# Pooling maps 0 to 5 in two halves of their columns, through a PSUM bank of their own

## The diff under test

Maps 0 to 5 no longer take a place in the ring. Each is done in two halves of the columns, in two neighbouring slots, in bank 5 by itself; VectorE reads each half with an instruction of its own. Bank 5 also receives the column sums of the layer norm, so maps and sums wait for one another there, and the three parts of the norm start in slots 28, 40 and 44 and no longer in 25, 29 and 33. Maps 6 and 7, in the last slot, stay as they were.

```diff
-        for s in self.slots:
-            if s.kind == "ga" and s.idx in (1, 3, 5):
-                s.map.append(s.idx - 1)
-            if s.kind == "q" and s.idx in (2, 4, 6):
-                s.map.append(s.idx - 1)
-        self.slots[-1].map = [6, 7]
+        at_slot = {(s.kind, s.idx): n for n, s in enumerate(self.slots)}
+        for jb, with_chunk in enumerate([("ga", 1), ("q", 2), ("ga", 3), ("q", 4), ("ga", 5), ("q", 6)]):
+            for h in range(2):
+                self.slots[at_slot[with_chunk] + h].map.append((jb, h))
+        self.slots[-1].map = [(6, 1), (7, 1)]
...
-        for k in range(3):
-            self.slots[25 + 4 * k].part.append(k)
+        for k, n in enumerate((28, 40, 44)):
+            self.slots[n].part.append(k)
             for i in range(4):
-                self.slots[25 + 4 * k + i].root += [(k, 4 * i + m) for m in range(4) if 4 * i + m < NROOT]
+                self.slots[n + i].root += [(k, 4 * i + m) for m in range(4) if 4 * i + m < NROOT]
...
+    map_bank = psum_t[:, 5, :]
     sums_bank = psum_t[:, 5, :].rearrange("p (a b) -> p a b", a=2)
...
-            through += [(p, "map", jb) for jb in s.map if jb < 7]
+            through += [(p, "map", jb) for jb, h in s.map if jb == 6]
...
+    def bank_users(p):
+
+        order = [x for s in p.slots for x in [("map",) + m for m in s.map if m[0] != 6] + [("sum", k) for k in s.part]]
+        return [x for x in order if x[0] == "map" or prev(p) is not None and x[1] < len(stat_parts(prev(p)))]
+
+    def map_cols(p, jb, h):
+        return [(h * p.N // 2, (h + 1) * p.N // 2)] if jb < 6 else splits(p.N)
...
-        def pool_map(p, jb):
+        def pool_map(p, jb, h):
...
             if key in through_no:
                 free_bank(key)
+            elif jb == 7:
+                pe.wait_ge(*score_in[last_sub(p) + (1,)])
+            users = bank_users(p)
+            n = users.index(("map", jb, h)) if ("map", jb, h) in users else 0
+            if n:
+                after_user(p, users[n - 1])
+            elif jb < 6 and no[p]:
+                pe.wait_ge(*b_out[prev(p), 7, 1])
+            for kc in range(2):
+                for a, b in map_cols(p, jb, h):
+                    out = map_bank[:, 0:b - a] if jb < 6 else bank(key)[:, a:b]
+                    mm = pe.matmul(out, lhsT=W[:, kc, (jb % 2) * 128:(jb % 2 + 1) * 128], rhs=diff_tile(p, 2 * pg + kc)[:, a:b],
+                                   start=(kc == 0), stop=(kc == 1))
+            mm.then_inc(*map_mm.up((p, jb, h)))
...
         def sum_up(q, k):
...
             if k == 0:
                 pe.wait_ge(*row_sum[q, DC - 1, 1])
-                pe.wait_ge(*b_out[q, 7])
-            else:
-                pe.wait_ge(*root_step[q, k - 1, 1])
+            after_user(p, users[users.index(("sum", k)) - 1])
...
-        def pool_mix(p, jb):
+        def pool_mix(p, jb, h):
             key = (p, "map", jb)
             dve.wait_ge(*th_done[p, "gp", jb])
-            dve.wait_ge(*map_mm[p, max(jb, 7) if jb >= 6 else jb])
-            dve.scalar_tensor_tensor(out=ab(p, 8 + jb), in0=bank(key)[:, 0:p.N], scalar=HALF[:, p.l, 16 + jb:17 + jb],
-                                     in1=gate_p(p, jb), op0=ALU.mult, op1=ALU.mult).then_inc(*b_out.up((p, jb)))
+            dve.wait_ge(*map_mm[p, 7 if jb == 6 else jb, h])
+            a, b = (h * p.N // 2, (h + 1) * p.N // 2) if jb < 6 else (0, p.N)
+            mixed = map_bank[:, 0:b - a] if jb < 6 else bank(key)[:, 0:p.N]
+            dve.scalar_tensor_tensor(out=ab(p, 8 + jb)[:, a:b], in0=mixed, scalar=HALF[:, p.l, 16 + jb:17 + jb],
+                                     in1=gate_p(p, jb)[:, a:b], op0=ALU.mult, op1=ALU.mult).then_inc(*b_out.up((p, jb, h)))
```

More of the change, by code:

```diff
@@ L390, in build_program @@
     ple_mm = sig("ple_mm", rows)
-    map_mm = sig("map_mm", [(p, jb) for p in passes for jb in range(8)])
+    map_mm = sig("map_mm", [(p,) + m for p, s in slots for m in s.map])
     score_mm = sig("score_mm", of_subs)
@@ L418, in build_program @@
     pool_step = sig("pool_step", [(p, j, k) for p, j in u_order for k in range(pool_steps(p)[j // 2])])
-    b_out = sig("b_out", [(p, jb) for p in passes for jb in range(8)])
+    b_out = sig("b_out", [(p,) + m for p, s in slots for m in s.map])
     edge_in = sig("edge_in", [(p, n, k) for p, n in edges for k in range(2)])
@@ L476, in free_bank @@
             elif kind == "map":
-                pe.wait_ge(*b_out[p, idx])
+                pe.wait_ge(*b_out[p, idx, 1])
             elif kind == "o":
@@ L521, in out_chunk @@
                     if k == 0:
-                        pe.wait_ge(*b_out[p, 5])
+                        pe.wait_ge(*b_out[p, 5, 1])
                     if c == 14:
-                        pe.wait_ge(*b_out[p, 7])
+                        pe.wait_ge(*b_out[p, 7, 1])
                     if c == 0:
@@ L555, in pool_map, with after_user @@
                 free_bank(key)
-            else:
[L557 to L562, removed]
+            elif jb == 7:
[12 more added lines that the diff above has]
+            mm.then_inc(*map_mm.up((p, jb, h)))
+        def after_user(p, user):
+            if user[0] == "map":
+                pe.wait_ge(*b_out[p, user[1], user[2]])
+            else:
+                pe.wait_ge(*root_step[prev(p), user[1], 1])
         def scores(p, n):
@@ L573, in scores @@
             if n == 0 and no[p]:
-                pe.wait_ge(*b_out[prev(p), 7])
+                pe.wait_ge(*b_out[prev(p), 7, 1])
             pe.matmul(score_bank, lhsT=q_tile(p, j)[:, i * 128:(i + 1) * 128], rhs=KT[:, :, i * 128:(i + 2) * 128], start=True,
@@ L625, in sum_up @@
             a, b = stat_parts(q)[k]
+            p = passes[no[q] + 1]
+            users = bank_users(p)
             if k == 0:
                 pe.wait_ge(*row_sum[q, DC - 1, 1])
-                pe.wait_ge(*b_out[q, 7])
-            else:
-                pe.wait_ge(*root_step[q, k - 1, 1])
+            after_user(p, users[users.index(("sum", k)) - 1])
             for i in range(2):
@@ L652, in pe_program @@
                     turns(p, n)
-                for jb in s.map:
-                    pool_map(p, jb)
+                for jb, h in s.map:
+                    pool_map(p, jb, h)
                 for n in s.value:
@@ L681, in gate @@
             if kind == "gp" and 0 < idx < 7:
-                act.wait_ge(*b_out[p, idx - 1])
+                act.wait_ge(*b_out[p, idx - 1, 1])
             if kind == "gp" and idx == 7:
@@ L1033, in dve_program @@
                     dve.wait_ge(*table["et"])
-                for jb in s.map:
-                    pool_mix(p, jb)
+                for jb, h in s.map:
+                    pool_mix(p, jb, h)
                 for n in s.value:
@@ L1114, in pool_program @@
                     if n:
-                        pool.wait_ge(*map_mm[passes[(n - 1) // 4], 2 * ((n - 1) % 4) + 1])
+                        pool.wait_ge(*map_mm[passes[(n - 1) // 4], 2 * ((n - 1) % 4) + 1, 1])
                     pool.dma_start(out=WP, in_=wP_d[p.l, s.idx // 2]).then_inc(*wp_in.up())
@@ L1127, in pool_program @@
                     pool.wait_ge(*ple_mm[p, DC - 1])
-                    pool.wait_ge(*b_out[p, 7])
+                    pool.wait_ge(*b_out[p, 7, 1])
                     pool.wait_ge(*score_mm[last_sub(p)])
```

## The computation

```python
def multiscale_pool(u, w_pool, pool_scale):
    # trailing mean over windows 2, 4, 8, 16 (one per channel group), minus the token
    ...
    diff = (pooled - ug).astype(u.dtype)
    mixed = jnp.einsum('bsgc,gcd->bsgd', diff, w_pool)      # the "pooling map"
    return mixed.reshape(B, S, POOL_WIDTH) * pool_scale

def hybrid_layer(x, p_i, ...):
    h = jnp.einsum('bsd,dc->bsc', x, w_in) + b_in
    q, k, v, g_attn, u_pool, g_pool = jnp.split(h, SPLIT_POINTS, axis=-1)
    a = banded_sink_attention(q, k, v, ...) * jax.nn.silu(g_attn)
    b = multiscale_pool(u_pool, w_pool, pool_scale) * jax.nn.silu(g_pool)
    mix = jnp.einsum('bsc,cd->bsd', jnp.concatenate([a, b], axis=-1), w_out)
    ple = jax.nn.sigmoid(jnp.einsum('bsd,de->bse', x, w_gate_ple)) * jnp.einsum('bsp,pd->bsd', p_i, w_ple)
    return layer_norm(DEEPNORM_ALPHA * x + mix + ple, ln_gain, ln_bias)
```

## Baseline

| | before |
|---|---|
| time, median of 3 runs | 2682.49 us (2681.8 to 2682.58) |
| the profiled execution: its time | 2682.97 us |
| its span on the slowest core | 2681.4 us |
| TensorE busy | 2556.7 us (95%) |
| VectorE busy | 1752.9 us (65%) |
| ScalarE busy | 1063.0 us (40%) |
| chain that ended last: TensorE, VectorE, issue | 83%, 8%, 4% |
| matmul lines of the maps (line 560) | 224 instructions |

### Profiler output for the unedited kernel

One profiled execution on the slowest core, in us unless ns is written; L12 is line 12 of the kernel. 1 busy time (PEld: TensorE's weight loads), 2 busy tenths in 40 slices (PEclk: granted clock), 3 DMA queues, 4 the chain that ended last, 5 costly groups with the idle time before them and its releaser, 6 DMA issues.

```text
span 2681.4 us, 57456 instructions; the slowest of 8 cores (2674.4 to 2681.4 us)
## 1 busy us (share of the span) xinstructions
PE 2556.7 (95%) x19028; PEld 1493.7 (56%) x19028; DVE 1752.9 (65%) x4904; ACT 1063.0 (40%) x2339; POOL 383.6 (14%) x718
## 2 busy tenths in 40 slices
PE   5999999999999999999999999999999989999994
PEld 3666656555565555555555444465555555555552
DVE  2566631877658777577765877767765787677645
ACT  1444410544325444154441544244441534344444
POOL 2111111111111111111111111111111221111110
PEclk8999999999999999999999999999999999999997
DMA  9666577767676666766667877876667989966673
GB/s 167 120 116 112 90 125 124 127 121 126 103 125 110 107 102 102 127 113 105 105 103 126 132 127 124 138 123 106 105 104 117 160 146 159 159 107 109 104 134 116
DMA packets 116158, 323.49 MB, mean 121 GB/s; under 512 B 12576, under 2 KB 42016, under 8 KB 115744
## 3 DMA queue, kind: packets, MB, share of 16 engines
q0 software_dynamic: 105888, 299.35, 68.4%
q1 hardware_dynamic: 9984, 20.47, 2.4%
HBM read 610.69 MB, written 8.39 MB: 231 GB/s over the span
## 4 chain that ended last, share of the span: by engine, by line
PE 83%; DVE 8%; issue 4%; DMA 2%; ACT 1%; DVEq 0%; POOL 0%; ACTq 0%; POOLq 0%
PE psum L499 53%; PE psum L532 19%; PE psum L601 2%; PE psum L586 2%; PE psum L575 2%; PE psum L545 2%; DMA arena<-mask 2%; DVE arena L841 1%; PE psum L509 1%; PE psum L560 1%; DVE arena L872 1%; DVE arena L892 0%; DVE arena L884 0%; DMA arena<-wO 0%; DVE arena L975 0%
## 5 line engine op out<-in xcount | busy, mean ns | idle before, releaser
L499 PE MATMUL psum<-arena 128*128 128x512 bf16 (+2 forms) x11120 | 1699.1, 310 | 50.1 <-DVE arena L997 18.4
L499 PEld LDWEIGHTS psum<-arena 128*128 128x128 bf16 x11120 | 908.4, 98 | 742.6 <-issue 76.9
L532 PE MATMUL psum<-arena 128*128 128x512 bf16 (+3 forms) x3584 | 534.0, 310 | 7.8 <-DVE arena L892 4.9
L872 DVE CUSTOM_DVE_ANT_0 arena<-psum,arena 128x256 f32<-128x256 f32 x608 | 270.3, 481 | 308.5 <-PE psum L575 307.1
L532 PEld LDWEIGHTS psum<-arena 128*128 128x128 bf16 x3584 | 295.3, 98 | 238.1 <-issue 12.0
L761 ACT ACTIVATE arena<-arena 128x257 f32<-128x257 f32 x608 | 303.3, 502 | 134.0 <-DVE arena L872 130.5
L1090 POOL DMA_DIRECT2D arena<-wA x272 | 144.9, 534 | 1125.7 <-PE psum L499 930.3
L1075 DVE SCALAR_TENSOR_TENSOR arena<-psum,arena 128x640 f32<-128x640 f32 (+3 forms) x128 | 101.0, 789 | 200.2 <-PE psum L532 200.1
L884 DVE TENSOR_SCALAR arena<-arena 128x256 bf16<-128x256 f32 x608 | 187.9, 351 | 62.9 <-DVE arena L879 53.6
L714 ACT ACTIVATE arena<-arena 128x640 f32<-128x640 f32 (+3 forms) x128 | 112.8, 892 | 289.4 <-DVE arena L987 289.4
L685 ACT ACTIVATE arena<-psum,arena 128x640 f32<-128x640 f32 (+3 forms) x128 | 98.2, 767 | 277.7 <-PE psum L499 277.6
(11 more groups left out here) (85 smaller groups left out, 1985.8 us busy)
## 6 DMA issues: line engine op xcount, KB each, us to landing
arena<-wA POOLq DMA_DIRECT2D x272, 512.0 KB, 6.1
arena<-wG POOLq DMA_DIRECT2D x128, 512.0 KB, 5.4
arena<-wO POOLq DMA_DIRECT2D x128, 512.0 KB, 5.6
arena<-wE POOLq DMA_DIRECT2D x128, 64.0 KB, 5.8
arena<-xT SPq DMA_DIRECT2D x4, 1536.0 KB, 11.5
arena<-xT SPq DMA_DIRECT2D x4, 1280.0 KB, 9.0
outT<-arena SPq DMA_DIRECT2D x16, 320.0 KB, 2.2
arena<-wP POOLq DMA_DIRECT2D x32, 128.0 KB, 5.6
```

The lines of the kernel that those rows point to most:

```text
L499: mm = pe.matmul(out[:, c:d], lhsT=W[:, dc, :], rhs=xh(p, dc, a + c, a + d), start=(dc == 0), stop=(dc == DC - 1))
L532: mm = pe.matmul(out[:, a:b], lhsT=W[:, c, :], rhs=ab(p, c)[:, a:b], start=(k == 0), stop=(k == DC - 1))
L872: dve.tensor_tensor_reduce(out=SC[:, k, hd, 0:256], in0=score_bank[:, hd * 256:hd * 256 + 256], in1=pair[:, hd, :], scale=-0.125, scalar=S ...
```

## Measured

The edit hardly moved the run time (-0.29%).

| | before | after |
|---|---|---|
| time, median | 2682.53 us | 2674.91 us |
| ratio to before (95% interval) | 1 | 0.9971 (0.9961 to 0.9981) |
| time of the profiled execution | 2682.97 us | 2674.35 us |
| span on its slowest core | 2681.4 us | 2672.8 us |

Each median is of 8 runs. The change gained 7.8 us (2682.53 less 2674.78; by the interval of the ratio, 5 to 10 us).

The account below looks back on a forecast made before the run. TensorE, busy 95% of the span, was taken to set the end. From 2682.5 us, less 12 (bank waits), less 4 (tanh cover), plus 14 (later norm), less 2.5 (earlier slots): about 2678 us, within 2664 to 2692.

Parts of the forecast that it names:

- a gain of 16 us from the maps: TensorE: 12 us of bank waits removed behind q and ga chunks, plus 4 us of tanh waits covered behind g chunks.
- a loss of 11.5 us (14 less 2.5) from the later norm steps: VectorE falling behind from slots 41 to 43 costs 14 us; 2 to 3 us that slots 25 to 33 lose now come off.
- the outcome that had the highest chance: Whole kernel: faster by over 0.2%, chance 0.44; within 0.2% and slower by over 0.2% got 0.28 each.
- 12 us were counted: TensorE's waits behind maps in the ring, recorded as 4.7 us after q and 3.5 us after ga chunks, all removed.
- Counted with 4 us: Second map halves behind 6 of 16 g chunks in a pass cover 4 us of the 9.9 us of tanh waits.
- some 2 us in each of the 7 passes: VectorE falls 4 us behind in slots 41 to 43; about half is absorbed before the attention values wait, 14 us in all.
- The strongest way to the other side: VectorE's lag is not absorbed at all: 4 us in 7 passes, 28 us, giving about 2692 us; no chance of its own.

## Review

### Why the prediction was right

The forecast was 2678 us, made of a gain of 16 us from the maps and a loss of 11.5 us (14 less 2.5) from the later norm steps; the measured 2674.91 us lies in its range. It is 0.29% faster, the outcome that had the highest chance (faster by over 0.2%, 0.44), although the central figure itself was only 0.17% faster. The main cause of the gain is the one named: pooling maps no longer take a place in the ring (the two pairs of banks that the long products, the chunks, write in turn), so the chunk behind a map does not wait for ScalarE to read the chunk just ahead of it. A kernel with the later norm steps but the maps still in the ring took 2693.89 us beside 2684.06 of the kernel before; the full change was 7.8 us faster than before. The maps are the only difference between the two: they are worth 9.8 + 7.8 = 17.6 us.

- **The recorded waits were less than the real ones.** 8.2 us were recorded behind q and ga chunks, and 12 us were counted because a matmul's drawn end covers the start of the next. With the halves one slot earlier, none of them behind a g chunk, the kernel was 3.8 us faster than before, 4.0 less than the change, so 17.6 - 4.0 = 13.6 us belong to the ring. In one slot the next chunk started 0.92 us after the start of the map, whose products take 0.54 us (estimated), while the recorded wait was 0.21 us.
- **The half behind a g chunk covers part of the wait for the tanh.** (The chunk behind a g chunk waits until ScalarE's tanh has read the g chunk's bank.) Counted with 4 us; that placement is worth 4.0 us: in the slot measured, a half there adds 0.19 us and not its own 0.27. The size was in part luck, for it was argued from the 13 recorded waits for the tanh (9.9 us), and by their times only 4 of these, 1.6 us in all, stand behind g chunks that get a half. The sum of the recorded waits did not show the gain (9.9 us before, 12.2 after), since most of it stands behind other g chunks; the starts of the chunks did.
- **On TensorE the halves cost nothing as such, and gain nothing as such.** Two products of 320 columns took 0.27 us, half of a whole map's estimated 0.54. The Trainium skill (TensorE: Matmul & The Clock Gate, section "Back-to-back issue gap") gives for an isolated matmul at the full clock a gap of columns over 2.4 plus 2.5 ns, an estimate of 136 ns for 320 columns; the trace's 0.27 us for two agrees. On VectorE, with 48 more readings, the work grew by 4.9 us (1757.8 for 1752.9 us). With halves that kept a place in the ring each, and the same late norm steps, the kernel was 65.6 us slower than before.
- **The later norm steps cost.** Counted with 14 us less 2.5 us that the earlier slots win back, 11.5 in all; that move by itself cost 9.8 us. The mechanism is as put: a pass has 50 slots, each a chunk and the short work behind it; in slots 41 to 43 VectorE was busy more than 4 us of every 5, the steps take 0.53 us each, and TensorE's short work then waits for it: the attention values in slot 45 (1.38 us in one 640-token pass), and in the 384-token pass the transposes in slot 44 (3.15 us). With the steps moved to slots 27, 31 and 36 the kernel took 2668.93 us, 15.1 us under before.
- **The two terms of that cost were both too small, and their difference came out by luck.** In the traces of the kernel with the norm moved alone and of the one before (chunk starts, median of the 8 cores, seven passes together) slots 40 to 47 took 23.6 us more and slots 25 to 34 took 13.4 us less. An estimated 7.5 us of each is the column sums that moved along (0.76 us each, or 0.44 for a short part, by the growth of slot 40). That leaves some 16 us lost and 6 us won back, where 14 and 2.5 were counted. The spread was off too: "some 2 us in each of the 7 passes". The seven passes lost 0.3, 0.4, 0.9, 1.7, 1.4, 4.6 and 0.6 us, 9.9 together; the pass of 384 tokens, whose slots last only some 3 us while a norm step of a 640-token pass stays as long, pays the most.

So both sides of the sum were right in kind, and as nets within 2 us in size; both nets erred to the slow side (16 for 17.6, 11.5 for 9.8), and that makes the 3 us between forecast and measurement. The strongest way to the other side, no lag absorbed and 28 us lost, did not happen.

### What to carry to other kernels

A short product that shares a ring of two accumulators with long ones makes the next long product wait for a bank that was filled just before the short one; give it a bank of its own, and put its pieces where the engine waits anyway. If that bank has another user, moving that user has a price of its own: run the move alone, since here more than half of the gain went there. The wait that a profile records for TensorE can be too short, as here (0.21 us recorded where 0.38 us passed), for the drawn ends of its matmuls cover part of it; read the distance from one start to the next.

### What the runs showed of the hardware

A wait of TensorE can cost more than its length. In the 384-token pass of the changed kernel, slot 44 (TensorE's timeline, a chunk ahead of the wait and the one behind it):

```profile
2223.32 2.76 PE L507 MATMUL psum<-arena 128*128 128x384 bf16 x16
...
2229.78 0.58 PE L609 MATMUL psum<-arena 128*128 128x128 bf16 x4 [3.15 <-DVE arena L909]
...
2231.12 3.65 PE L507 MATMUL psum<-arena 128*128 128x384 bf16 x16
2234.60 0.39 PE L624 MATMUL psum<-arena 128*128 128x128 bf16 x4
```

Windows over slots 44 and 45 of that pass:

```profile
2223.27:2230.91 7.64, 4.49 (x31) 2.98 (x29) 6.32 (x24) 2.44 (x7) 1.58 (x3) 0.91 1.03 161
2230.91:2235.51 4.60, 4.08 (x22) 2.24 (x21) 3.91 (x15) 0.80 (x4) 0.20 (x1) 0.78 0.55 105
```

After 3.15 us without work the granted clock (the third number from the end) fell below 1: part of the stretch ran at 1.2 GHz. The chunk behind the wait took 3.48 us to the next product (2231.12 to 2234.60), the one ahead of it 2.61 us (2223.32 to 2225.93, the start of the scores): 0.9 us on top of the wait. In the changed kernel the clock falls there on all 8 cores; in the kernel before on none, and the same slot took 3.68 us at a granted clock of 1.00:

```profile
2236.58:2240.26 3.68, 3.58 (x27) 2.12 (x25) 2.91 (x11) 1.07 (x2) 0.53 (x1) 1.00 1.01 159
```

The Trainium skill (TensorE: Matmul & The Clock Gate, section "Part 1: The HAM clock gate") says that the array's clock is throttled to half by default and that activity releases it; the trace agrees (granted clock 0.91 and 0.78 in the two stretches around the wait, 1.00 in the slot without one).
